# Block one's feed-forward with its upward tiles in pairs of half-size products, and another order at both ends of block three's feed-forward

## The diff under test

In block one the eight stages are replaced by a class of its own. Upward tiles 0 and 1 are made as before. The other 30 are made in 15 pairs: the two tiles, two halves of the inner dimension and two halves of the tokens form a 2x2 by 2x2 product, and seven products of four weight tiles and 512 tokens each (84 matmuls instead of 96) are combined. GpSimd makes four sums of weight pieces for each pair, VectorE combines the products from PSUM. The sums of the activations are made once, from x times the gain, by ScalarE and VectorE while TensorE works on tiles 0 and 1. The downward product is made after each pair for the two inner tiles of the pair before, 8 output tiles of 12 matmuls, and each is added to x. The last four inner tiles are taken together: for output tiles 0 to 3 as two parts (one by each pair), for 4 to 7 in one go of 24 matmuls. The number of downward matmuls and the bytes of the weights stay the same. The weight stream goes on through the same four slots, and three more raw buffers are added.

In block three the order of ScalarE's work at the opening changes, the low parts of one sum come later on VectorE, and in the last pair VectorE splits the gated tile of the pair before, scales and convolves the first row between the drains, with the last products still to be drained.

The diff, cut to its core:

```diff
 class PairStream:
 
     SIGNALS = ("raw0", "raw1", "raw2", "raw3", "raw4", "hi_ready", "split_done", "used", "summed")
-    SLOTS, RAWS, OPENING = 5, 5, 8
-    CHUNKS = dict(tile=4, pair=14, down=8, quad=2)
-
-    def __init__(self, core, sb, units, early):
+    SLOTS, RAWS = 5, 5
+    CHUNKS = dict(tile=4, pair=14, down=8, part=4, quad=2)
+
+    def __init__(self, core, sb, units, early=(), of=None, first=0):
 
         self.core, self.nc, self.units = core, core.nc, units
-        self.raw = [sb(f"raw{n}", [P, 4 * P]) for n in range(self.RAWS)]
+        if of:
+            self.raw = of.raw + [sb(f"raw{n}", [P, 4 * P]) for n in range(len(of.raw), self.RAWS)]
+            self.slots = [(hi[:, :], lo[:, :]) for hi, lo in zip(of.hi, of.lo)]
+            self.opened = of.SLOTS
+            free = [first] * len(of.raw) + [0] * (self.RAWS - len(of.raw))
+            sent = list(of.raw_end) + [0] * (self.RAWS - len(of.raw))
+        else:
+            self.raw = [sb(f"raw{n}", [P, 4 * P]) for n in range(self.RAWS)]
+            hi = [sb(f"hi{n}", [P, 2 * P], F32R) for n in range(self.SLOTS)]
+            lo = [sb(f"lo{n}", [P, 2 * P], F32R) for n in range(self.SLOTS)]
+            self.slots = [(hi[n][:, :], lo[n][:, :]) for n in range(self.SLOTS)]
+            self.opened, free, sent = 0, [0] * self.RAWS, [0] * self.RAWS
         self.sum = sb("sum", [P, 4 * P])
-        hi = [sb(f"hi{n}", [P, 2 * P], F32R) for n in range(self.SLOTS)]
-        lo = [sb(f"lo{n}", [P, 2 * P], F32R) for n in range(self.SLOTS)]
-        self.slots = [(hi[n][:, :], lo[n][:, :]) for n in range(self.SLOTS)] + early
+        self.ring, self.opening = len(self.slots), len(self.slots) + len(early) if early else 0
+        self.slots += early
         self.first, self.pieces, self.pairs_before = [], [], []
...
+        self.end, self.raw_end, self.raw_free = n, sent, free
...
+    def wait_used(self, eng, n):
+        eng.wait_ge(self.used, n + self.opened)
+
+    def wait_split(self, eng, n):
+        eng.wait_ge(self.split_done, n + self.opened)
...
-    normed, up = core.pair("ff_in", B_HI, B_LO, KT * T), core.pair("ff_up", A_HI, A_LO, KT * T)
-    ffn, spare = squared_relu_stages(core, rows, a["w_up"][0], a["w_down"][0], normed, up)
-    ffn[0].opening = Prepared(core, core.x, None, None, core.eps5)
-    last = ffn[-1]
-    ffn[-1] = Stage(last.w, KT, last.take, up, fed=True,
-                    **next_operand(core, core.x, g["gain_1_2"], normed, g["final_norm_g"], spare))
+    sb = Arena(core, "ff", (TAIL, TAIL + WEIGHT_ROOM))
+    normed = core.pair("ff_in", B_HI, B_LO, KT * T)
     linears(core, "ff", [Stage(a["w_out"][0], KT, add_to(nc, core.x), core.h, opening=Operand(core, mix, None, core.h),
-                               **next_operand(core, core.x, g["norm2_g"], normed))]
-            + ffn, sb, Mixers(core, a, c_in, g, z, mix2, normed))
+                               **next_operand(core, core.x, g["norm2_g"], normed))],
+            sb, FeedForward(core, a, g, normed, Mixers(core, a, c_in, g, z, mix2, normed)))
...
+class FeedForward:
...
+        LAST = self.LAST = FT1 // 2 - 1
+        tiles = self.tiles = [("tile", 0), ("tile", 1)]
+        for p in range(1, LAST + 1):
+            tiles.append(("pair", p))
+            if p < LAST:
+                tiles.append(("down", p - 1))
+        self.ends_at = len(tiles)
+        tiles += [("part", LAST - 1), ("part", LAST)] + [("quad", m) for m in range(4, KT)]
+        self.pair_at = {p: u for u, (kind, p) in enumerate(tiles) if kind == "pair"}
+        self.down_at = {p: u for u, (kind, p) in enumerate(tiles) if kind == "down"}
...
+        self.t1 = lambda k: (part(w_pair, k, 1), part(w_pair, k, 0))
+        self.t2 = lambda k: (part(w_pair, k + 4, 0), part(w_pair, k + 4, 1))
+        self.t3 = self.half(normed, 1)
+        self.t4 = lambda k: tuple(buf[:, k * BANK:(k + 1) * BANK] for buf in t4)
+        self.t3_held, self.t4_held = (lambda k, rows=rows: rows[:, k * BANK:(k + 1) * BANK] for rows in (t3_rows, t4_rows))
+        self.held = lambda k: (self.w_part(k, 0), self.w_part(k + 4, 1), self.t4_held(k))
+        self.operands = (self.half(normed, 0), self.t1, self.t2, self.half(normed, 1, 4), self.t3, self.half(normed, 0, 4), self.t4)
...
+    def tensor(self, pe):
+
+        core, st, normed = self.core, self.st, self.normed
+        whole = lambda bank, pair: [(core.bank(bank + hf), self.half(pair, hf)) for hf in range(2)]
+
+        def down(p):
+            pe.wait_ge(self.hidden_made, p + 1)
+            for m, (bank, when) in enumerate(self.banks[self.down_at[p]]):
+                pe.wait_ge(self.drained, when)
+                st.product(pe, whole(bank, self.hidden), (st.chunk(self.down_at[p], m),))
+
+        for s in range(2):
+            pe.wait_ge(self.taken, self.taken_before + s - 1)
+            st.product(pe, whole(2 * s, normed), [st.chunk(s, c) for c in range(4)],
+                       ready=self.fed if s == 0 else None, before=self.fed_before)
+            if s == 0:
+                self.opening.pe_stat(pe)
+        pe.wait_ge(self.opening.rstd_ready, 1)
+        for p in range(1, self.LAST + 1):
+            u = self.pair_at[p]
+            for j, ((bank, when), operand) in enumerate(zip(self.banks[u], self.operands)):
+                if when:
+                    pe.wait_ge(self.drained, when)
+                if p == 1 and j in (1, 4):
+                    pe.wait_ge(self.t_made, {1: 12, 4: 16}[j])
+                st.product(pe, [(core.bank(bank), operand)], (st.chunk(u, 2 * j), st.chunk(u, 2 * j + 1)))
+            if p < self.LAST:
+                down(p - 1)
+        u = self.ends_at
+        pe.wait_ge(self.hidden_made, self.LAST)
+        for m, (bank, when) in enumerate(self.end_banks):
+            pe.wait_ge(self.drained, when)
+            st.product(pe, whole(bank, self.hidden), (st.chunk(u, m),), stop=False)
+        pe.wait_ge(self.hidden_made, self.LAST + 1)
+        for m, (bank, _) in enumerate(self.end_banks):
+            st.product(pe, whole(bank, self.hidden_last), (st.chunk(u + 1, m),), start=False)
+        for m in range(4, KT):
+            pe.wait_ge(self.taken, self.taken_before + (m - 3 if m < 6 else m - 1))
+            for c, pair in enumerate((self.hidden, self.hidden_last)):
+                st.product(pe, whole(2 * (m % 2), pair), (st.chunk(u + m - 2, c),), start=(c == 0), stop=(c == 1))
...
+        act.wait_ge(self.taken, self.taken_before)
+        st.wait_used(act, st.first[0])
+        scale(0)
+        self.split(act, 1, 0, 2)
+        scale(1)
+        highs(0)
+        self.split(act, 1, 2)
+        scale(2)
+        highs(1)
+        self.opening.act_rstd(act)
+        scale(3)
+        self.split(act, 2, 0, 1)
+        highs(2)
+        self.split(act, 2, 1, 2)
+        highs(3)
+        self.split(act, 2, 2, 4)
+        for k in range(4):
+            scalar.activation(self.t3(k)[0], self.t3_held(k), ACT.Copy).then_inc(self.t_high, 1)
+        for p in range(1, self.LAST + 1):
+            u = self.pair_at[p]
+            self.split(act, u, 4 if p == 1 else 0, 6)
+            st.wait_used(act, st.chunk(u, 2))
+            if p > 1:
+                act.wait_ge(self.drained, self.drained_before[self.pair_at[p - 1]] + 5)
+            scalar.activation(self.snap, core.bank(self.banks[u][0][0]), ACT.Identity).then_inc(self.snapped, 1)
+            self.split(act, u, 6)
+            if p < self.LAST:
+                self.split(act, u + 1)
+        u = self.ends_at
+        self.split(act, u)
+        self.split(act, u + 1)
+        self.split(act, u + 2)
+        mid(0)
+        self.split(act, u + 3)
+        mid(1)
+        mid(2)
+        self.split(act, u + 4)
+        mid(3)
+        self.split(act, u + 5)
+        for m in range(4, KT):
+            if m == KT - 1:
+                self.then.split_hi(act, 0)
+            mid(m)
...
+        def drain(p):
+            u = self.pair_at[p]
+            n, before, bank = st.first[u], self.drained_before[u], lambda j: core.bank(self.banks[u][j][0])
+            add = lambda out, x, y: vector.tensor_tensor(out, x, y, ALU.add)
+            st.wait_used(dve, n + 6)
+            dve.wait_ge(self.snapped, p)
+            add(self.both, self.snap, bank(2)).then_inc(self.drained, 1)
+            dve.wait_ge(self.drained, before + 1)
+            add(self.cross, self.both, bank(1)).then_inc(self.drained, 1)
+            dve.wait_ge(self.drained, before + 2)
+            st.wait_used(dve, n + 8)
+            add(rows[0][:, BANK:T], self.cross, bank(3)).then_inc(self.drained, 1)
+            st.wait_used(dve, n + 10)
+            own.mark(add(rows[1][:, 0:BANK], self.both, bank(4)))
+            add(rows[1][:, BANK:T], self.cross, bank(4)).then_inc(self.drained, 1)
+            st.wait_used(dve, n + 12)
+            add(rows[0][:, 0:BANK], self.snap, bank(5)).then_inc(self.drained, 1)
+            st.wait_used(dve, n + 14)
+            own.join()
```

(177 more changed lines are left out.)

136 lines of the change are left out of this document (added).

## The program it belongs to

```python
        h2 = rms_norm(x, norm2_g[l])
        up = jnp.square(jax.nn.relu(jnp.einsum('bsd,df->bsf', h2, w_up[l])))
        x = x + jnp.einsum('bsf,fd->bsd', up, w_down[l])
    return rms_norm(x, final_norm_g)
```

## The kernel as it stood

| what | value |
|---|---|
| time, median of 3 executions | 3559.84 us (3557.84 to 3560.04) |
| time of the profiled execution | 3556.96 us |
| its span | 3555.1 us |
| TensorE busy (matmuls) | 3313.8 us, 93%, 15688 matmuls |
| VectorE busy | 1981.1 us, 56% |
| ScalarE busy | 1215.1 us, 34% |
| GpSimd busy | 1444.5 us, 41% |
| block one's feed-forward, first to last matmul's start | 642.8 to 1340.7 us |
| block three's pairs and downward products | about 2853 to 3522 us |

### Its profile

How to read it: one execution, slowest core, us unless ns; L and a number is a source line. 1 busy time by engine, 2 the same in 40 slices (tenths; PEclk the granted TensorE clock), 3 DMA queues, 4 the chain that set the end, 5 groups by cost and what they waited for, 6 DMA issues and landing times. The chain is left out here.

```text
span 3555.1 us, 43030 instructions
## 1 busy us (share of the span) xinstructions
PE 3313.8 (93%) x15688; PEld 2638.5 (74%) x15688; DVE 1981.1 (56%) x2230; ACT 1215.1 (34%) x2326; POOL 1444.5 (41%) x1569
## 2 busy tenths in 40 slices
PE   6999998999999999999897999979999789999987
PEld 4667886888888888876685688867767567878775
DVE  4565223423131347756854667648132788788877
ACT  3333113211111133335742555455233522222323
POOL 3222323322222244330043156448304467787863
PEclk9999998999999999999998999989999899999998
DMA  3000111111111111120011010033312212111113
GB/s 92 24 24 25 39 28 45 47 48 50 48 49 49 47 50 51 42 54 24 7 42 45 16 33 28 21 89 104 63 19 69 89 36 60 48 57 46 53 53 122
DMA packets 354334, 172.03 MB, mean 48 GB/s; under 512 B 78320, under 2 KB 349168, under 8 KB 354160
## 3 DMA queue, kind: packets, MB, share of 16 engines
q1 hardware_dynamic: 344752, 161.28, 16.1%
q10 hardware_dynamic: 9408, 8.42, 0.7%
HBM read 161.27 MB, written 8.39 MB: 48 GB/s over the span
## 5 line engine op out<-in xcount | busy, mean ns | idle before, releaser
L240 POOL TENSOR_TENSOR ff_lo<-ff_raw,ff_hi 128x256 fp32r<-128x256 f32 x386 | 346.5, 900 | 769.5 <-ACT ff_hi L219 769.5
L219 ACT ACTIVATE ff_hi<-ff_raw 128x256 fp32r<-128x256 f32 x386 | 160.5, 417 | 776.0 <-PE psum_all L264 765.7
L444 POOL TENSOR_TENSOR cf_lo<-cf_raw,cf_hi 128x256 fp32r<-128x256 f32 x317 | 311.6, 1001 | 166.6 <-ACT cf_hi L437 165.4
L264 PE MATMUL psum_all<-ff_in_hi,ff_hi 128*128 128x512 f32 x896 | 352.6, 393 | 0.0
L264 PE MATMUL psum_all<-ff_in_hi,ff_lo 128*128 128x512 f32 x896 | 348.6, 389 | 0.0
L264 PE MATMUL psum_all<-ff_in_lo,ff_hi 128*128 128x512 f32 x896 | 348.6, 389 | 0.0
L437 ACT ACTIVATE cf_hi<-cf_raw 128x256 fp32r<-128x256 f32 x317 | 129.9, 416 | 353.1 <-PE psum_all L483 324.1
L1049 DVE TENSOR_TENSOR x_resid<-x_resid,psum_all 128x1024 f32 (+1 forms) x48 | 58.6, 1221 | 292.3 <-PE psum_all L264 292.3
L264 PE MATMUL psum_all<-h_hi,dr_hi 128*128 128x512 f32 x448 | 185.4, 414 | 19.6 <-POOL dr_lo L240 11.9
L231 POOL CAST dr_hi<-dr_raw 128x256 fp32r<-128x256 f32 x112 | 58.2, 520 | 351.5 <-PE psum_all L264 313.2
L264 PE MATMUL psum_all<-ff_up_hi,ff_hi 128*128 128x512 f32 x512 | 199.2, 389 | 0.0
(11 more groups left out here) (498 smaller groups left out, 8353.5 us busy)
## 6 DMA issues: line engine op xcount, KB each, us to landing
cf_raw<-ffn_w_up_dram SPq DMA_DIRECT2D x88, 256.0 KB, 2.9
ff_raw<-w_up_dram SPq DMA_DIRECT2D x64, 256.0 KB, 2.7
ff_raw<-w_down_dram SPq DMA_DIRECT2D x64, 256.0 KB, 2.7
dr_raw<-w_in_dram SPq DMA_DIRECT2D x56, 256.0 KB, 2.8
cf_raw<-ffn_w_down_dram SPq DMA_DIRECT2D x52, 256.0 KB, 2.6
ff_raw<-w_in_dram SPq DMA_DIRECT2D x48, 256.0 KB, 2.9
wh_raw<-w_in_dram SPq DMA_DIRECT2D x32, 256.0 KB, 2.8
ca_raw<-ca_wo_dram SPq DMA_DIRECT2D x32, 256.0 KB, 2.7
```

The lines of the kernel that those rows point to most:

```text
L219: self.nc.scalar.activation(self.hi[slot][:, :], self.raw[raw][:, at:at + 2 * P], ACT.Copy) \
L240: self.nc.gpsimd.tensor_tensor(self.lo[slot][:, :], self.raw[raw][:, at:at + 2 * P], self.hi[slot][:, :].bitcast(F32), ALU.subtract).then_ ...
L264: last = self.nc.tensor.matmul(out[:, n:n + step], wt[slot][:, w], x[:, a], start=(k == 0 and m == 0), stop=(k == self.kts - 1 and m == 2))
L444: self.nc.gpsimd.tensor_tensor(lo, self.source(u, c), hi.bitcast(F32), ALU.subtract).then_inc(self.split_done, 1)
```

## A guess before measuring

The prediction took TensorE, busy all the time in block one's feed-forward, as the bound. Its terms, 41 - 5 - 5 - 7 - 2 + 6 = 28 us, gave 3532 us, range 3519 to 3545.

## On the chip

Faster: a run takes 1.1% less time than it did.

| what | before | after |
|---|---|---|
| time, median of 4 executions | 3559.94 us (3557.84 to 3560.30) | 3518.23 us (3517.32 to 3520.32) |
| span of the profiled execution | 3555.1 us | 3518.4 us |
| TensorE busy, matmuls | 3313.8 us, 15688 | 3266.3 us, 15508 |

The ratio is 0.9885, 95% interval 0.9870 to 0.9901: 41.7 us faster. The time lies 0.8 us under the low end of the forecast range, and the gain is 1.5 times the forecast one.

What follows compares the result with a forecast made beforehand.

Steps and rivals of the forecast that it cites:

- its largest term: Block one's feed-forward: 12 matmuls fewer in each of 15 pairs, 180 x 0.2276 = 41 us off the path.
- 5 us for losses inside the pairs: Block one's pairs: 0.3 us lost a pair, 5 us, scaled down from block three's 12 us over some 18 pairs.
- 6 us for block three: Block three's new order: 5 us back at the last gated tile and 1 or 2 at its opening; summed as 6.
- 5 at the opening: Block one's opening: activation sums must be split before the second product of pair 1, 5 us lost.
- 7 at the end: Block one's end: block two's first tile waits for the last operand row, about 7 us idle.
- 2 for the clock: Block one's opening and end: the clock may dip behind the gaps there, 2 us lost.
- 5.8 us of VectorE for a row: Block one's end: VectorE needs 1222 + 1285 + 2 x 1647 ns = 5.8 us for each output tile.
- 46 us of VectorE against 33 us of TensorE: Block one's end: VectorE's 8 output tiles last 46 us and more, TensorE's products from the first one on 33 us.
- the forecast's strongest way to a slower kernel: Block one's pairs: with four slots GpSimd falls behind, 3 us a pair, 45 us, about 3572 us; slower by over 0.2%: 0.04.
- 5 for the last gated tile: Block three's end: the 6.5 us wait for the last gated tile should mostly go, 5 us back.
- 1 for the opening: Block three's opening: the new order gives 1 or 2 us back.
- TensorE's waits for GpSimd's low parts in block three: Block three: read as waits at the opening, for low parts and rows, beside the 5 us taken for block one's opening.

## Looking back

### Why the prediction was right in its direction and short in its size

The main cause of the measured outcome is the count of matmuls. In block one's feed-forward TensorE was busy for all 698.3 us before, at 0.227 us a matmul, and the seven half-size products take 180 matmuls out. When the seventh product of each of the 15 pairs was computed twice, which puts 180 matmuls back and leaves all other engines' work alone, the stretch grew by 40.9 us, from 672.0 (with block one's change alone) to 712.9, and the kernel took 3560.7 us, the time of before. The forecast said 180 x 0.2276 = 41 us; this step was right to 0.1 us. The forecast's direction and its largest term held. Its sum of 28 us was 14 us short, and the measured time lies 0.8 us under its range, because of two other terms: 5 us for losses inside the pairs that did not occur, and 6 us for block three that came out at 15.

**The edges of block one.** The forecast took 14 us off for them: 5 at the opening, 7 at the end, 2 for the clock. Measured: a stretch of 712.9 us with the matmuls put back, against 698.3 before, so 14.6 us. Of these 12.1 us are four waits, 5.3 us at the opening and 0.7 + 2.8 + 3.3 us at the end; the other 2.5 us are time in which TensorE was busy (700.9 us for 3079 matmuls, against 698.3 before), of which the 3.6 us at half clock around the opening's wait explain some 1.8. The Trainium skill, "TensorE: Matmul & The Clock Gate", section "What's actually happening", describes the two levels, 1.2 and 2.4 GHz, set by how busy the array has been; the trace agrees, with a granted clock of 0.89 over the 30 us around the opening's wait and 1.00 in the 580 us behind it. The mechanism of the end was right in kind but not in place: the forecast let TensorE wait for the last operand row and took 5.8 us of VectorE for a row. Its 7 us came out (6.8 measured) partly by luck: its own terms put 46 us of VectorE against 33 us of TensorE, 13 us apart, and it did not say what fills the other 6. VectorE takes 5.07 us a row there (row after row in the trace), since its sums run in 1217 ns, with GpSimd mostly idle, and not in the 1647 ns that the forecast took; eight such rows are 40.6 us. TensorE waits 2.8 us at output tile 6 and 3.3 us before block two's first weight tile, whose high parts ScalarE makes only behind row 6. With these made one tile sooner the same time was waited two inner tiles later (0.5 and 3.4 us for the operand's rows); with one VectorE sum a row left out the two waits fell from 2.8 and 3.3 us to 1.0 and 1.6.

**Loss inside the pairs: the first step that failed.** The forecast took 0.3 us for each pair, 5 us in all, from an average in block three: 0.2329 us a matmul against 0.2276, or 12 us in some 18 pairs, with GpSimd busy 418 of 540 us. That average mixes two kinds of pair. In block three one pair in two follows a downward product and one follows another pair directly. Three neighbouring stretches of the kernel before, each cut at its first matmul: a pair behind a downward product, a pair behind that pair, a downward product:

```profile
2969.38:2988.42 19.04, 19.04 (x86) 15.77 (x85) 10.68 (x11) 6.34 (x15) 13.45 (x16) 1.00 0.19 57
2988.42:3008.88 20.46, 20.34 (x86) 15.22 (x85) 19.39 (x15) 7.18 (x16) 20.29 (x17) 1.00 0.13 40
3008.88:3030.64 21.76, 21.76 (x98) 18.02 (x97) 21.37 (x20) 4.30 (x9) 13.40 (x14) 1.00 0.21 61
```

In the second pair GpSimd is busy 20.29 of 20.46 us, so it most likely sets the pace (no run tried it); behind a downward product the pair takes 19.04 us, 84 matmuls at 0.2267 us, and nothing is lost. The three stretches take 61.26 us and lose 1.42; 540 us hold some nine of them, which is the whole 12 us. In block one every pair but the first stands behind a downward product. A pair of block one after the change, and the downward product behind it:

```profile
713.74:732.78 19.04, 19.04 (x86) 15.77 (x85) 10.82 (x11) 6.35 (x15) 13.34 (x15) 1.00 0.18 56
732.78:754.54 21.76, 21.76 (x98) 18.02 (x97) 14.93 (x12) 3.36 (x8) 11.20 (x12) 1.00 0.17 48
```

The same 19.04 us, with four slots instead of five, and over 580 us of such units TensorE is never idle, at 0.2265 us a matmul. So the 5 us weren't there, and neither was the forecast's strongest way to a slower kernel, four slots too few.

**Block three: the second and larger one.** The forecast gave 6 us for the new order there, 5 for the last gated tile and 1 for the opening. Alone it made the kernel 15.0 us faster, and its stretch went from 731.5 to 716.7 us. In the traces of before and after (13.6 us), by the starts of the same matmuls, 4.0 us come at the opening up to the first pair's seventh product, none in the pairs behind it (546.4 us in both), 5.5 us in the last pair, and 4.1 us at the end. So the term of 5 us for the last gated tile was about right (TensorE's wait for it went from 6.5 to 2.9 us), the opening gave 4 us instead of 1, and the last pair was put at nothing. The failed step was a reading: TensorE's waits for GpSimd's low parts in block three, 7.6 us the longest of them, were put down to the opening. The longest stands in the last pair, 3442 to 3450 us:

```profile
3450.34 1.19 PE L483 MATMUL psum_all<-x_pair,cf_hi 128*128 128x512 f32 x2 [7.62 <-POOL cf_lo L444]
3447.42 1.06 ACT L3311 ACTIVATE work<-work 128x1024 f32<-128x1024 f32 x1 [13.51 <-DVEq L3450]
```

ScalarE stood 13.51 us before one gelu, and the high parts of all but the first two chunks of the last pair stood behind it. The change moves the gelu behind the pair's eleventh chunk of weights; with that move alone taken back the wait was there again (7.7 us), the last pair took 35.9 us instead of 30.9 and the kernel 3525.1 instead of 3518.2 us. The diff shows the move, and the forecast didn't price it. Shorter waits also left less time at the low clock. Before, at the opening, in the last pair and in the end:

```profile
2853.00:2893.00 40.00, 30.91 (x105) 23.06 (x104) 38.67 (x35) 11.06 (x23) 20.25 (x18) 0.83 0.16 46
3435.00:3460.00 25.00, 15.58 (x56) 11.89 (x55) 18.51 (x19) 4.74 (x11) 16.39 (x16) 0.80 0.10 33
3460.00:3523.00 63.00, 55.92 (x236) 44.87 (x235) 45.96 (x61) 24.76 (x54) 31.83 (x35) 0.95 0.36 124
```

And after:

```profile
2828.00:2868.00 40.00, 31.10 (x115) 23.00 (x114) 38.67 (x36) 11.57 (x27) 25.38 (x20) 0.91 0.15 46
3407.00:3427.00 20.00, 15.64 (x58) 11.31 (x57) 19.32 (x16) 4.16 (x11) 19.32 (x15) 0.91 0.14 41
3437.00:3486.00 49.00, 44.87 (x194) 35.87 (x193) 41.23 (x53) 22.61 (x47) 29.82 (x31) 1.00 0.34 117
```

At half clock for (1 - clock) x 2 of each window, that is 13.6 + 10.0 + 6.3 = 30 us before and 7.2 + 3.6 + 0 = 11 us after. Matmuls start every 0.43 us in such a time instead of every 0.23, but much of it falls into the waits themselves and costs nothing there. The rows of the whole stretch give the split: TensorE stood idle for 33.4 us before and 23.9 after (731.50 - 698.13 and 717.90 - 693.98), and was busy 698.1 and 694.0 us with the same 2934 matmuls. So 9.5 of the 13.6 us are shorter waits and 4.1 us are matmuls at full clock instead of half. This split is read from the traces and was not tested by a run of its own. How the opening's 4.0 us divide between the several moves there was not tried either.

**The sum.** Measured by parts, 40.9 for the matmuls, 14.6 off for the edges, 15.0 for block three: 41.3 us, against 41.7 measured for the whole. The forecast had 41 - 5 - 14 + 6 = 28; of the 13 us between, 9 are block three, 5 the loss inside the pairs, and the edges take back 0.6.

### What to carry to other kernels

Where one engine never idles in a stage, first price removed work of that engine in full, as it was paid here; the bill is then the stage's edges: list each wait there with its instruction and the engine in front of it. Don't size a new loop by the average of a like one; cut that one at its units first, since a unit's cost can depend on what precedes it. A single long wait in a list of waits must be found in time before it is explained, and the chain followed back: here the engine named (GpSimd) was two steps behind a ScalarE instruction that stood too early in its engine's order.

### What the runs showed of the hardware that was not expected

Block one's feed-forward reproduces to 0.4 us: it took 698.3 and 698.3 us in two kernels that share the old form, 672.4, 672.0 and 672.0 us in three that share the new one. Block three's varies a little more, 717.9, 716.7 and 716.4 us in three kernels with the new order. What varies most between executions is elsewhere: the untouched stretch through blocks two and three took 1150.1 us before, 1153.1 after, 1147.9 with block one alone and 1146.1 with the seventh product twice. The last of these, for the same 5502 matmuls:

```profile
1657.70:2803.80 1146.10, 1024.08 (x5502) 804.37 (x5500) 659.48 (x935) 544.50 (x1073) 417.53 (x466) 0.96 0.16 43
```

So 3 to 4 us to either side in a single time of this kernel are chance, and a change of that size in one stage is seen in the stage's own length and not in the total: the 4.1 us of the sum left out did not show in the medians.

What a wait does to the clock varies from execution to execution. Around the wait of 5.3 us at block one's opening the clock was low for some 6.6 us in the profiled execution after (0.89 over 30 us), and for 3.6 us (0.94) in the profiled executions of all five other kernels with the new form. The waits of 2.8 and 3.3 us at its end left the granted clock at 1.00 in the execution after, but not in that with block one's change alone, where some 3 us at half clock followed:

```profile
1290.00:1340.00 50.00, 43.96 (x179) 34.27 (x178) 37.58 (x35) 29.36 (x38) 11.58 (x14) 0.97 0.14 39
```
